# Folding the pooling group's output matrix into the input projection of a hybrid decoder block

## The chip, the cores and the metric

The kernel runs on the 8 cores of one Trainium2 chip. Each core takes 2048 of the 16384 tokens (batch 2 x 8192) in two groups of 1024, and no core talks to another. The metric is the time of one execution on the device, in microseconds, of the slowest core.

## The reference

The block works on x of 8192 tokens x 1024 channels, twice. Cut to what matters:

```python
h = rmsnorm(x, g_pre_mix) * (1 + sc1) + sh1            # sc1, sh1 = parts of c @ w_ada + b_ada
u_pool, u_x, u_b, u_c, z_a, z_b = split(h @ w_in)       # six times 1024 columns
pg  = causal_multiscale_pool(u_pool)                    # 4 groups of 256 channels, windows 2, 4, 8, 16:
                                                        # mean over the last w tokens, minus u_pool itself
y_a = einsum('bsgc,gcd->bsgd', pg, w_pool) * pool_scale # per group a 256 x 256 product
y_b = (u_b * causal_dwconv(u_c * u_x, conv_w, conv_b)) @ w_bout
x   = x + gt1 * rmsnorm((sigmoid(z_a) * y_a + sigmoid(z_b) * y_b) @ w_o, g_post_mix)
h   = rmsnorm(x, g_pre_ffn) * (1 + sc2) + sh2
gate, val = split(causal_dwconv(h @ w_up, ...))         # 2 x 2816 columns
x   = x + gt2 * rmsnorm((gelu(gate) * val) @ w_down, g_post_ffn)
```

The pooling works along tokens, one channel at a time, and `w_pool` mixes the channels of one group at one token. So the two can change places, and then `w_pool` can be multiplied into the columns of `w_in` that make `u_pool`.

## The kernel before

Channels lie on the 128 partitions, tokens along the free axis. A group `g` (0 or 1) has 1024 tokens and a halo of 17, 1041 columns in all, in three tiles `n` of 357, 342 and 342 columns (`TB`). A product makes one output chunk `c` of 128 channels for one tile: 8 matmuls over the 1024 input channels, gathered in one of 8 PSUM banks. `take` hands the banks out in turn, and the matmuls of group number i wait until group i-8 has been read out.

Every engine has its order written out by hand. TensorE, for each g: `P` (the pooled projection, chunks 0 to 7), `ZA` (the gate of the pooled branch), the products `wp` with `w_pool` (two matmuls per chunk and tile, on the pooled values `pg`), then `UX`, `UC`, `UB` (the convolution branch, chunk by chunk), `ZB` with `BO` and `WO`, and then the feed-forward part `up` and `down`. In group 0 the `P` products start before the shift `sh1` is known: `plain` makes h without the shift, and `shifted` makes it with the shift for all that comes later. (In the pooled value the shift cancels, as the mean minus the value itself.) The products `ada` (c times `w_ada`) are single-column matmuls put in between.

ScalarE reads `P` out of PSUM into U (`u_evac`, L632), takes the sigmoid of `ZA` (`sig_a`, L640) and does half of the squares and norms. VectorE forms the window sums (`window_part` in group 0, `window_sums` in group 1: one add of the shifted array for each doubling of the window, L996 and L1024, then one subtract, L1001, L1009, L1033), and `merge_a` (L1043) multiplies each `wp` bank by the scale and the sigmoid. In group 0 a `wp` product waits for two chunks of window sums, and `sig_a` of chunk c waits for the merge of chunk c-3.

Weights come from DRAM as float32 and are cast to bf16 on the way by GpSimd's DMA queue, in blocks of 128 x 2048 (`w_down`: 128 x 1408), into a ring of 13 slots in the fixed order of `ring_plan`. The load of entry i waits until the last product that reads entry i-13 has ended (`final_group`). At the start that queue carries the three tiles of x too: `load(0)`, `load(1)` and four `w_ada` blocks first, then `P` blocks 0 and 1, `load(2)`, `P` blocks 2 and 3, and four more `w_ada` blocks.

The start of group 0 on TensorE is `ones(1, 0, 0)`, `ones(1, 0, 1)` (the sums of squares), `ada` 4 to 7, and then `P`. VectorE's `norm_first` multiplies x by the root of a tile, ahead of `plain`.

The last tile of group 1 is done in two halves of 171 tokens (`LO`, `HI`, `LAST`). Its result is added in place into X, whose rows hold 8 pieces of 342 columns, and SyncE stores it in one piece for the first half and two for the second (L1415, L1418); each run of contiguous bytes is 171 floats, 684 bytes.

Of the kernel before, what the change touches and what calls it, by code (L numbers as in the profile page):

```python
# [11 lines left out]
D = 1024  # L12
# [58 lines left out]
def ring_plan():  # L71

    plan = [(("ada", j), "w_ada", j, 2048) for j in (4, 5, 6, 7)]
    plan += [(("P", 0, p), "w_in", p, 2048) for p in range(4)]
    plan += [(("ada", j), "w_ada", j, 2048) for j in range(4)]
    for p in range(4):
        plan.append((("ZA", 0, p), "w_in", 16 + p, 2048))
        if p == 0:
            plan.append((("WP", 0), "w_pool", 0, 2048))
        if p >= 2:  # L80
            plan += [(("ada", 2 * p + i), "w_ada", 2 * p + i, 2048) for i in (4, 5)]
    for g in range(NG):
        for p in range(4) if g > 0 else ():
            plan.append((("P", g, p), "w_in", p, 2048))
            if p == 1:
                plan.append((("WP", g), "w_pool", 0, 2048))
            plan.append((("ZA", g, p), "w_in", 16 + p, 2048))
        for b in range(4):
            plan.append((("UX", g, b), "w_in", 4 + b, 2048))
            plan.append((("UC", g, b), "w_in", 12 + b, 2048))  # L90
            if g == 0:
                plan.append((("ada", 12 + 2 * b), "w_ada", 12 + 2 * b, 2048))
            plan.append((("UB", g, b), "w_in", 8 + b, 2048))
            if g == 0:
                plan.append((("ada", 13 + 2 * b), "w_ada", 13 + 2 * b, 2048))
        for b in range(4):
            plan.append((("ZB", g, b), "w_in", 20 + b, 2048))
            plan.append((("BO", g, b), "w_bout", b, 2048))
# [16 lines left out]
def final_group(tag):  # L115

    kind, x = tag[0], tag[1:]
    if kind == "ada":
        return ("ada", x[0])
    g = x[0]  # L120
    if kind == "WP":
        return ("wp", g, 7, NTILE - 1)
# [9 lines left out]
def emit(known):  # L132
    nc = bass.Bass("TRN2", target_bir_lowering=False)

    def dram(name, shape):
        return nc.dram_tensor(name, shape, F32, kind="ExternalInput").ap()

    dr = {"w_ada": dram("w_ada", [24, 128, 2048]), "w_in": dram("w_in", [24, 128, 2048]),
          "w_pool": dram("w_pool", [1, 128, 2048]), "w_bout": dram("w_bout", [4, 128, 2048]),
          "w_o": dram("w_o", [4, 128, 2048]), "w_up": dram("w_up", [22, 128, 2048]),  # L140
          "w_down": dram("w_down", [16, 128, 1408])}
    xT = dram("xT", [NG, 128, NCH * NT])
# [6 lines left out]
    with ExitStack() as es:  # L149
# [12 lines left out]
        SA = buf("aS", F32, 45320 // 4)  # L162
# [69 lines left out]
        U = [area(G, 16416 + 4164 * s, NT) for s in range(2)]  # L232
        PA = [area(G, 24744 + 4164 * s, NT) for s in range(2)]
        PB = [area(G, 33072 + 4164 * s, NT) for s in range(2)]
        PG = [[area(TA, 2052 * k, NM, BF16) for k in range(2)], [area(SQ4, 2052 * k, NM, BF16) for k in range(2)]]
# [3 lines left out]
        U0 = [area(G, 4164 * c, NT) for c in range(NCH)]  # L239
        P0 = [area(G, 33312 + 4164 * s, NT) for s in range(2)]  # L240
        PG0 = [area(TA, 2052 * c, NM, BF16) for c in range(4)] + [area(SQ4, 2052 * c, NM, BF16) for c in range(2)]
        SIGA = [area(SA, 33312 + 1368 * i, 342) for i in range(8)] + [area(TA, 8208, 342)]
        TC = [area(SA, 44256 + 68 * s, CW) for s in range(2)]

# [18 lines left out]

        OF = area(SA, 0, NCH * NO)
# [6 lines left out]
        def pg(g, c):  # L271
            return PG0[c % 6] if g == 0 else PG[c // 2 % 2][c % 2]

# [31 lines left out]
        UE, PL, PGR, SG, MG = sem("u"), sem("pool"), sem("pg"), sem("sig"), sem("mrg")  # L305
        UXE, VE, AC, CV, QE = sem("ux"), sem("v"), sem("acc"), sem("conv"), sem("q")
# [8 lines left out]
        FREED = {"ada": CT, "ss": RSX, "p": UE, "za": SG, "wp": MG, "ux": UXE, "uc": VE, "ub": QE, "zb": SG,  # L315
# [23 lines left out]
        def _(e):  # L339
            def take(*name):  # L340

                i = len(groups)
                if i >= 8:
                    old = groups[i - 8]
                    s = of_dn(*old[1:]) if old[0] == "dn" else FREED[old[0]]
# [31 lines left out]
            def proj(kind, g, c, n, first):  # L377

                if n == 0 and c % 2 == 0:
                    loaded((kind, g, c // 2))  # L380
# [3 lines left out]
            def wp(g, p):  # L384

                if p == 0:
                    loaded(("WP", g))
                e.wait_ge(*PGR.at(g, 2 * p))
                e.wait_ge(*PGR.at(g, 2 * p + 1))
                for mm in range(2):  # L390
                    for n in range(NTILE):
                        run(("wp", g, 2 * p + mm, n), wide(n, XM),
                            [(wt(("WP", g), 2 * p + kk, mm), part(pg(g, 2 * p + kk), n, XM)) for kk in range(2)])
# [50 lines left out]

            e.wait_ge(*INIT.at("ones"))
            ones(1, 0, 0)
            ones(1, 0, 1)
            e.wait_ge(*CT.at("ctb"))
            for j in range(4, 8):
                ada(j)  # L450
            for g in range(NG):

                if g == 0:


                    for p in range(4):
                        for n in range(2):
# [4 lines left out]
                            proj("P", g, 2 * p + 1, n, 0)  # L462
                        if p == 1:
# [8 lines left out]
                    for p in range(4):  # L472
# [8 lines left out]
                        if p < 3:  # L481
                            wp(g, p)
# [3 lines left out]
                else:  # L486
# [9 lines left out]
                    for p in range(1, 4):  # L496
# [3 lines left out]
                        for n in range(NTILE):  # L500
                            proj("ZA", g, 2 * p, n, XM)
                        wp(g, p - 1)
                        for n in range(NTILE):
                            proj("ZA", g, 2 * p + 1, n, XM)

                for c in range(NCH + 1):
                    if c < NCH:
# [4 lines left out]
                        if c == 0:  # L512
                            wp(g, 3)
# [83 lines left out]
        def _(e):  # L597
# [31 lines left out]
            def u_evac(g, c, n):  # L629
                e.wait_ge(*FULL.at("p", g, c, n))  # L630
                u = U0[c] if g == 0 else U[c % 2]
                e.activation(part(u, n, 0), bank("p", g, c, n)[:, 0:wide(n, 0)],  # L632
                             AF.Copy).then_inc(*UE.on("p", g, c, n))

            def sig_a(g, c, n):
                e.wait_ge(*FULL.at("za", g, c, n))
                if c >= 3:
                    e.wait_ge(*MG.at("wp", g, c - 3, n))
                w = wide(n, XM)
                e.activation(SIGA[3 * (c % 3) + n][:, 0:w], bank("za", g, c, n)[:, 0:w],  # L640
                             AF.Sigmoid).then_inc(*SG.on("za", g, c, n))

# [105 lines left out]
            squares1(0, 0)  # L748
            squares1(0, 1)
            rs(1, 0, 0, RS0[0])  # L750
            rs(1, 0, 1, RS0[1])
            e.wait_ge(*DERS.at("a1"))
            plain(0)
            plain(1)
            for g in range(NG):

                if g == 0:
                    for p in range(4):
                        for n in range(2):
                            u_evac(g, 2 * p, n)  # L760
                            if (p, n) == (1, 0):
                                squares1(0, 2)
                            u_evac(g, 2 * p + 1, n)
# [17 lines left out]
                else:  # L781
# [9 lines left out]
                    for p in range(1, 4):  # L791
                        for c in (2 * p, 2 * p + 1):
                            e.wait_ge(*PGR.at(g, c - 2))
# [123 lines left out]
        def _(e):  # L917
# [6 lines left out]
            def tt_free(which, g, n, c):  # L924
# [3 lines left out]
                else:  # L928
# [3 lines left out]
                    elif which == 2 and g == 0:  # L932
                        e.wait_ge(*FULL.at("wp", 0, NCH - 1, NTILE - 1))
# [49 lines left out]
            def window_part(c, k):  # L983
# [4 lines left out]
                b, hi = (0, TB[2]) if k == 0 else (TB[2] + 1 - 16, NT)  # L988
                src, out = U0[c], pg(0, c)
                e.wait_ge(*UE.at("p", 0, c, 1 + k))  # L990
                for st in range(p + 1):
                    dst = P0[taken[0] % 2]
# [4 lines left out]
                                    ALU.add).then_inc(*PL.on(0, c, k, st))  # L997
                    e.wait_ge(*PL.at(0, c, k, st))
                    src = dst
                if k == 1:  # L1000
                    e.scalar_tensor_tensor(out[:, TB[2] - XM:NM], src[:, TB[2]:NT], 1.0 / w, U0[c][:, TB[2]:NT],  # L1001
                                           ALU.mult, ALU.subtract).then_inc(*PGR.on(0, c))
                    return
                if c >= 6:
                    e.wait_ge(*FULL.at("wp", 0, 1, NTILE - 1))

                e.tensor_tensor(TC[s][:, :], src[:, XM:XM + CW], TAB[:, (1 + p) * CW:(2 + p) * CW],
# [506 lines left out]
```

## Time and profile before

| | |
|---|---|
| median of 3 runs | 1017.18 us (1016.85 to 1017.84) |
| the profiled execution, its own time | 1018.03 us |
| its span on the slowest core (core 3) | 1016.5 us (cores: 1014.3 to 1016.5) |
| mean granted TensorE clock, by core | 0.988 to 0.995 |
| TensorE busy | 968.1 us, 95%, 7030 matmuls |
| VectorE busy | 679.2 us, 67% |
| ScalarE busy | 528.5 us, 52% |
| DMA written on the core's side | 104.45 MB, mean 103 GB/s |

The span runs from the first to the last instruction of a core; the execution's own time holds 1.5 us more. Busy matmuls overlap in the trace (one is shown with 306 ns where the next starts 146 ns later), so counts times the spacing of starts give TensorE's time, not counts times durations.

### The profile page before, as it was taken

The page shows a single profiled execution, that of the slowest core. Times are in us where ns is not written, and L with a number is a line of the kernel's source. Part 1 is how long each engine was busy: PE and PEld are TensorE (multiplying, and loading weights), DVE is VectorE, ACT ScalarE, POOL GpSimd, SP SyncE. Part 2 cuts the span into 40 slices and gives each one's busy share as a digit, 9 for nine tenths or more (in the row PEclk, how much of TensorE's full clock was granted, in tenths as well). Part 3 has the DMA queues.
Part 4 walks back from the last instruction along what each step waited for, and adds up shares of the span by engine and source line. Part 5 has one row for each costly group of instructions (what it writes and reads, how often), then busy time and mean ns, then how long its engine had stood idle before and what let it go on. Part 6 is the DMA issues. An engine that isn't in the chain of part 4 may idle for free.

```text
span 1016.5 us, 19907 instructions; the slowest of 8 cores (1014.3 to 1016.5 us)
## 1 busy us (share of the span) xinstructions
PE 968.1 (95%) x7030; PEld 650.0 (64%) x7030; DVE 679.2 (67%) x1020; ACT 528.5 (52%) x980; POOL 90.5 (9%) x175
## 2 busy tenths in 40 slices
PE   2799999999999999999999999999999999999994
PEld 1466666666666666666666666666666666666674
DVE  3589744535755998994378774553675599899156
ACT  2462222135577888864455322213557788885222
POOL 3020211100101011001010010000010100000000
PEclk9999999999999999999999999999999999999998
DMA  9999499901864776328589749440185463331225
GB/s 197 196 169 154 65 169 171 168 11 23 120 109 60 113 113 87 56 32 152 118 155 175 240 93 168 72 84 2 21 130 99 66 111 55 57 59 30 43 52 116
DMA packets 30336, 104.45 MB, mean 103 GB/s; under 512 B 3232, under 2 KB 7456, under 8 KB 28704
## 3 DMA queue, kind: packets, MB, share of 16 engines
q0 software_dynamic: 24336, 86.06, 52.8%
q1 hardware_dynamic: 5904, 17.12, 6.1%
q8 instruction: 59, 0.97, 0.4%
q14 instruction: 37, 0.30, 0.1%
HBM read 176.57 MB, written 8.39 MB: 182 GB/s over the span
## 4 chain that ended last, share of the span: by engine, by line
PE 87%; DVE 4%; DMA 4%; issue 2%; ACT 2%; DVEq 0%; POOL 0%; ACTq 0%; SPq 0%; POOLq 0%
PE ps L357 74%; PE ps L425 12%; DMA ring<-w_ada 2%; DMA aS<-xT 1%; DVE aG L996 1%; PE ps L365 1%; DVE aT L951 1%; DVE aS L1063 0%; DVE aS L1052 0%; DVE aG L1043 0%; ACT aH L626 0%; DVE aH L1126 0%; ACT L602 0%; ACT L649 0%; ACT aH L745 0%
## 5 line engine op out<-in xcount | busy, mean ns | idle before, releaser
L357 PE MATMUL ps<-aH,ring 128*128 128x342 bf16 (+1 forms) x4416 | 658.6, 309 | 7.2 <-ACT aH L739 3.1
L357 PEld LDWEIGHTS ps<-aH,ring 128*128 128x128 bf16 x4416 | 427.6, 97 | 223.7 <-issue 8.6
L425 PE MATMUL ps<-aG,ring 128*128 128x342 bf16 (+2 forms) x1166 | 154.9, 294 | 0.0
L425 PEld LDWEIGHTS ps<-aG,ring 128*128 128x128 bf16 x1166 | 108.5, 97 | 45.1
L357 PE MATMUL ps<-aG,ring 128*128 128x342 bf16 x768 | 119.0, 307 | 2.8 <-ACT aS L649 1.9
L357 PEld LDWEIGHTS ps<-aG,ring 128*128 128x128 bf16 x768 | 74.0, 97 | 41.1 <-issue 4.1
L661 ACT ACTIVATE aS<-ps 128x342 f32<-128x342 f32 x156 | 62.4, 456 | 29.3 <-PE ps L357 29.1
L1258 DVE TENSOR_TENSOR aS<-ps,aS 128x342 f32<-128x342 f32 (+1 forms) x48 | 24.7, 515 | 49.8 <-PE ps L357 49.6
L649 ACT ACTIVATE aS<-ps 128x342 f32<-128x342 f32 x48 | 21.0, 458 | 68.4 <-PE ps L357 64.8
L661 ACT ACTIVATE aG<-ps 128x342 f32<-128x342 f32 x108 | 44.0, 455 | 22.5 <-PE ps L357 22.3
L807 ACT ACTIVATE aS<-ps 128x342 f32<-128x342 f32 (+1 forms) x48 | 21.9, 457 | 62.7 <-PE ps L357 62.7
L1063 DVE TENSOR_TENSOR aS<-aS,aT 128x342 f32<-128x342 f32 (+1 forms) x88 | 44.1, 507 | 14.7 <-ACT aT L605 14.5
L1091 DVE COPY aS<-ps 128x342 f32<-128x342 f32 (+2 forms) x26 | 12.3, 477 | 57.5 <-PE ps L425 57.5
L812 ACT ACTIVATE aS<-aS,prm_s 128x1026 f32<-128x1026 f32 x16 | 19.9, 1244 | 59.2 <-DVE aS L1258 59.2
L1067 DVE SCALAR_TENSOR_TENSOR aX<-aS,der,aX 128x342 f32<-128x342 f32 (+1 forms) x88 | 49.0, 567 | 0.0
L1365 POOL DMA_DIRECT2D ring<-w_up x44 | 23.2, 528 | 274.4 <-PE ps L357 268.4
L1052 DVE TENSOR_TENSOR aS<-ps,aS 128x342 f32<-128x342 f32 x48 | 24.6, 512 | 34.3 <-PE ps L357 28.4
L1115 DVE SCALAR_TENSOR_TENSOR aS<-aS,prm_s 128x1024 f32<-128x1024 f32 x36 | 44.6, 1278 | 2.3 <-ACT aS L675 2.3
L1365 POOL DMA_DIRECT2D ring<-w_in x48 | 26.2, 554 | 208.5 <-PE ps L357 95.2
L1119 DVE SCALAR_TENSOR_TENSOR aS<-aS,prm_s 128x1024 f32<-128x1024 f32 x36 | 44.5, 1277 | 0.0
L357 PE MATMUL ps<-aH,ones 128*128 128x342 bf16 (+1 forms) x144 | 26.2, 329 | 17.6 <-ACT aH L626 16.5
L675 ACT ACTIVATE aS<-aS,prm_s 128x1024 f32<-128x1024 f32 x36 | 42.7, 1240 | 0.0
(92 smaller groups left out, 928.7 us busy)
## 6 DMA issues: line engine op xcount, KB each, us to landing
ring<-w_in POOLq DMA_DIRECT2D x48, 512.0 KB, 18.2
ring<-w_up POOLq DMA_DIRECT2D x44, 512.0 KB, 9.6
ring<-w_ada POOLq DMA_DIRECT2D x24, 512.0 KB, 22.6
ring<-w_down POOLq DMA_DIRECT2D x32, 352.0 KB, 5.2
yT<-aX SPq DMA_DIRECT2D x3, 1368.0 KB, 10.6
ring<-w_bout POOLq DMA_DIRECT2D x8, 512.0 KB, 13.4
ring<-w_o POOLq DMA_DIRECT2D x8, 512.0 KB, 8.2
aX<-xT POOLq DMA_DIRECT2D x2, 1368.0 KB, 23.7
```

Source lines behind the costliest of these rows:

```text
L357: m = e.matmul(ps[:, 0:cols], l, r, start=i == 0, stop=i == len(pairs) - 1)
L425: m = e.matmul(ps[:, 0:wide(n, XO)], wd(g, c, f), gb(f, n), start=f == 0, stop=f == NFF - 1)
L661: e.activation(part(RR[s][v], n, XM), bank("up", g, f, v, n)[:, 0:wide(n, XM)], AF.Copy).then_inc(*RE.on("up", g, f, v, n))
L675: e.activation(AA[f % 3][v][:, :], RR[RSLOT[f]][v][:, 2:2 + NO], AF.Identity, bias=prm(C_FB + ch), scale=prm(C_FW + 88 + ch)).then_inc(*A0 ...
L807: e.activation(part(UX[c % 2], n, XV), bank("ux", g, c, n)[:, 0:wide(n, XV)], AF.Copy).then_inc(*UXE.on("ux", g, c, n))
L1052: e.tensor_tensor(TMPB[i % 2][:, 0:w], bank("bo", g, n, c)[:, 0:w], SIGB[i % 4][:, 0:w], ALU.mult).then_inc(*BM.on("bo", g, n, c))
L1063: e.tensor_tensor(ov(c), ov(c), rst[:, 0:w], ALU.mult).then_inc(*ON.on(which, g, n, c))
L1067: e.scalar_tensor_tensor(x, ov(c - 1), der(scol + c - 1), x, ALU.mult, ALU.add).then_inc(*XR.on(which, g, n, c - 1))
L1115: e.scalar_tensor_tensor(a[:, :], r[:, 1:1 + NO], prm(C_FW + 44 + ch), a[:, :], ALU.mult, ALU.add).then_inc(*A1.on(g, f, v, 1))
L1119: e.scalar_tensor_tensor(a[:, :], r[:, 0:NO], prm(C_FW + ch), a[:, :], ALU.mult, ALU.add).then_inc(*A1.on(g, f, v))
L1258: e.tensor_tensor(part(VV[s], n, XV), bank("uc", g, c, n)[:, 0:wide(n, XV)], part(UX[s], n, XV), ALU.mult).then_inc(*VE.on("uc", g, c, n))
L1365: e.dma_start(out=RING[s][:, 0:cols], in_=dr[wname][b]).then_inc(*WL[s].on(tag, by=16))
```

## The change

- Once, at the start, `fold(p)` computes for each group p the product of `w_in`'s pooled columns and `w_pool`: `w_pT` (those columns, transposed by the host in layout alone) is the stationary side, `w_pool` the moving one, 16 matmuls of 256 columns for each p. ScalarE and VectorE (`fold_evac`; VectorE takes two of four banks for p = 0 and 1) copy the result as bf16 into four ring slots, where group 0's `P` reads it. SyncE stores the four slots to DRAM (`w_fold`), and group 1 loads its `P` weights from there as bf16.
- All `wp` products are gone. U has eight buffers in both groups; the pooled value is written over U, and `merge_a` is one instruction of 1026 columns for each chunk, on SBUF, in place of three of 342 from PSUM.
- At the start GpSimd's queue has `load(0)`, `w_ada` 4 to 7, `load(1)`, `w_pool`, T0, T1, `load(2)`, T2, T3, `w_ada` 0 to 3. The slots of the folded blocks take no load.
- `ones(1, 0, 1)` now comes behind `ada` 7, ScalarE takes the first tile's root and squares in another order, and VectorE has `norm_first(0)` ahead of `square1(0, 1)` and the copies of `fold_evac(0)` behind `norm_first(1)`.
- TensorE gets 134 matmuls of 128 columns whose result is not used (`idle`), between and behind the first `ada` products.
- The last tile's two halves are written to buffers of their own (`FIN`) and stored in four pieces, each contiguous on both sides (2736 bytes for each partition).

```diff
@@ ring_plan
-    plan += [(("P", 0, p), "w_in", p, 2048) for p in range(4)]
+    plan.append((("WP",), "w_pool", 0, 2048))
+    for p in range(4):
+        plan += [(("T", p), "w_pT", p, 2048), (("P", 0, p), None, p, 2048)]
...
-            plan.append((("P", g, p), "w_in", p, 2048))
-            if p == 1:
-                plan.append((("WP", g), "w_pool", 0, 2048))
+            plan.append((("P", g, p), "w_fold", p, 2048))
@@ TensorE
+            def fold(p):
+                if p == 0:
+                    loaded(("WP",))
+                loaded(("T", p))
+                t, w = RING[slot["T", p]], RING[slot["WP",]]
+                for i in range(4):
+                    ps = take("fold", p, i)
+                    for k in range(2):
+                        for j in range(2):
+                            lo = 1024 * j + 128 * (2 * i + k)
+                            m = e.matmul(ps[:, 256 * k:256 * k + 256], t[:, lo:lo + 128],
+                                         w[:, 256 * (2 * p + j):256 * (2 * p + j) + 256], start=j == 0, stop=j == 1)
+                    m.then_inc(*FULL.on("fold", p, i))
...
+            def idle(count):
+                for _ in range(count):
+                    e.matmul(PS[7][:, 0:128], ONES[:, :], ONES[:, :], start=True, stop=True)
             ones(1, 0, 0)
-            ones(1, 0, 1)
             e.wait_ge(*CT.at("ctb"))
             for j in range(4, 8):
                 ada(j)
+                idle(22 if j < 7 else 44)
+            ones(1, 0, 1)
+            idle(24)
...
+                    fold(0)
                     for p in range(4):
                         for n in range(2):
...
                             proj("P", g, 2 * p, n, 0)
                             proj("P", g, 2 * p + 1, n, 0)
+                            if n == 0 and p < 3:
+                                fold(p + 1)
...
-                        if p < 3:
-                            wp(g, p)
@@ ScalarE
             squares1(0, 0)
+            rs(1, 0, 0, RS0[0])
             squares1(0, 1)
-            rs(1, 0, 0, RS0[0])
-            rs(1, 0, 1, RS0[1])
             e.wait_ge(*DERS.at("a1"))
             plain(0)
+            rs(1, 0, 1, RS0[1])
+            fold_evac(0)
             plain(1)
@@ VectorE
             def merge_a(g, p):
+                for c in (2 * p, 2 * p + 1):
+                    e.wait_ge(*SG.at("za", g, c, NTILE - 1))
+                    e.wait_ge(*PGR.at(g, c, 1 if g == 0 else None))
+                    if c >= 1:
+                        e.wait_ge(*MG.at("a", g, c // 2))
+                    e.scalar_tensor_tensor(MRG[:, c * NM:(c + 1) * NM], U[c][:, 0:NM], prm(C_PSC + c),
+                                           siga(g, c)[:, :], ALU.mult, ALU.mult).then_inc(*MG.on("a", g, c))
...
             square1(0, 0)
+            norm_first(0)
             square1(0, 1)
-            norm_first(0)
-            norm_first(1)
             for j in range(4, 8):
                 ada(j)
...
             plain(0)
+            norm_first(1)
+            fold_evac(0)
+            e.wait_ge(*XN.at(1, 0, 1, NCH - 1))
             plain(1)
+            fold_evac(1)
@@ SyncE
+            e.wait_ge(*WFA.at("fold", 3, 3))
+            for p in range(4):
+                e.wait_ge(*WFA.at("fold", p, 2 if p < 2 else 3))
+                if p < 2:
+                    e.wait_ge(*WFD.at("fold", p, 3))
+                e.dma_start(out=dr["w_fold"][p], in_=RING[slot["P", 0, p]][:, :]).then_inc(*WST[p].on(by=16))
...
+            for n in (3, 4):
+                for k in range(2):
+                    lo = NCH * (TB[2] - XO) + 4 * 171 * (2 * (n - 3) + k)
+                    e.wait_ge(*XR.at(4, 1, n, 4 * k + 3))
+                    e.dma_start(out=yT[1][:, lo:lo + 4 * 171],
+                                in_=FIN[n, k][:, :]).then_inc(*ST[2].on(*((1,) if (n, k) == (4, 1) else (1, n, k)), by=16))
```

## Rows read from the trace of the kernel before

**Rows 1.** The page: busy time of each engine, and the chain by engine.

```profile
PE 968.1 (95%) x7030; PEld 650.0 (64%) x7030; DVE 679.2 (67%) x1020; ACT 528.5 (52%) x980; POOL 90.5 (9%) x175
...
PE 87%; DVE 4%; DMA 4%; issue 2%; ACT 2%; DVEq 0%; POOL 0%; ACTq 0%; SPq 0%; POOLq 0%
```

**Rows 2.** Waits of PE, whole run: us in total, times, longest.

```profile
PE ps L357 <- ACT aH L739: 3.1, 1, 3.1
PE ps L357 <- DVE aG L1043: 2.1, 2, 1.6
...
PE ps L357 <- DVE aQ L1098: 1.9, 1, 1.9
```

**Rows 3.** Timeline of PE, group 0: start, us, line, operation.

```profile
15.03 2.54 PE L357 MATMUL ps<-aH,ones 128*128 128x357 bf16 x8 [15.03 <-ACT aH L626]
...
32.48 12.22 PE L357 MATMUL ps<-aH,ring 128*128 128x357 bf16 x64 [3.10 <-ACT aH L739]
...
62.66 3.65 PE L357 MATMUL ps<-aH,ring 128*128 128x342 bf16 x24
...
66.72 4.82 PE L357 MATMUL ps<-aH,ring 128*128 128x342 bf16 x32 [0.40 <-DVE aH L974]
...
104.27 7.16 PE L357 MATMUL ps<-aH,ring 128*128 128x344 bf16 x48
...
111.26 1.91 PE L357 MATMUL ps<-aT,ring 128*128 128x342 bf16 x12
```

**Rows 4.** Issues at 2.4, 4.8, 4.8 and 6.0 us; last number is us to landing.

```profile
aX<-xT POOLq DMA_DIRECT2D x1, 1368.0 KB, 14.2
ring<-w_ada POOLq DMA_DIRECT2D x1, 512.0 KB, 24.2
ring<-w_in POOLq DMA_DIRECT2D x1, 512.0 KB, 27.1
...
aX<-xT POOLq DMA_DIRECT2D x1, 1368.0 KB, 33.2
```

**Rows 5.** Timeline of the start on ACT and DVE, and the PSUM copies by shape.

```profile
16.48 1.62 ACT L626 ACTIVATE aH<-aX 128x342 bf16<-128x342 f32 x4 [1.71 <-DMA aX<-xT]
...
20.97 0.55 ACT L602 ACTIVATE aT<-ps,epsb 128x342 f32<-128x342 f32 x1 [1.82 <-PE ps L357]
...
30.08 3.93 ACT L739 ACTIVATE aH<-aS,der 128x357 bf16<-128x357 f32 x8 [7.98 <-DVE der L1197]
...
19.25 7.01 DVE L964 TENSOR_TENSOR aS<-aX,aT 128x357 f32<-128x357 f32 x16 [0.97 <-ACT aT L605]
...
L1091 DVE COPY aS<-ps x26: 325/512/517, 462.3 to 1002.2; 128x342 f32<-128x342 f32 x13, 128x340 f32<-128x340 f32 x8, 128x171 f32<-128x171 f32 x5
```

**Rows 6.** DVE in group 0: four window adds, and an instruction of 1026 columns on SBUF.

```profile
90.84 3.82 DVE L996 TENSOR_TENSOR aG<-aG 128x698 f32<-128x698 f32 x4
...
L1263 DVE SCALAR_TENSOR_TENSOR aS<-aS,prm_s x16: 1274/1288/1291, 115.1 to 670.1; 128x1026 f32<-128x1026 f32 x16
```

**Rows 7.** Timeline of DVE, group 1: end of the norm, first product with UC.

```profile
543.52 1.05 DVE L1067 SCALAR_TENSOR_TENSOR aX<-aS,der,aX 128x342 f32<-128x342 f32 x2
...
594.09 0.52 DVE L1258 TENSOR_TENSOR aS<-ps,aS 128x344 f32<-128x344 f32 x1
```

**Rows 8.** The end: SyncE's issues, landings (1368 KB at 997.2, 342 KB, 8 KB at 1.1), packets.

```profile
1007.72 1.16 SPq L1418 DMA_DIRECT2D yT<-aX  x2
...
yT<-aX SPq DMA_DIRECT2D x1, 1368.0 KB, 6.4
yT<-aX SPq DMA_DIRECT2D x2, 342.0 KB, 7.4
ctf<-cT SPq DMA_DIRECT2D x1, 8.0 KB, 2.5
...
DMA packets 869, 0.58 MB, mean 116 GB/s; under 512 B 24, under 2 KB 869, under 8 KB 869
```

**Rows 9.** A store of SyncE issued at about 515 us, beside weight loads; us to landing.

```profile
yT<-aX SPq DMA_DIRECT2D x1, 1360.0 KB, 37.7
```

More of the change, by code:

```diff
@@ L161, in emit @@
         G = buf("aG", F32, 45056 // 4)
[L162 removed]
+        SA = buf("aS", F32, 45760 // 4)
         TA = buf("aT", F32, 9876 // 4)
@@ L379, in proj @@
                 if n == 0 and c % 2 == 0:
-                    loaded((kind, g, c // 2))
+                    if kind == "P" and g == 0:
+                        e.wait_ge(*WFA.at("fold", c // 2, 2 if c < 4 else 3))
+                        if c < 4:
+                            e.wait_ge(*WFD.at("fold", c // 2, 3))
+                    else:
+                        loaded((kind, g, c // 2))
                 name = (kind.lower(), g, n, c) if kind == "ZB" else (kind.lower(), g, c, n)
                 run(name, wide(n, first), [(wt((kind, g, c // 2), k, c % 2), hv(k, n, first)) for k in range(8)])
-            def wp(g, p):
+            def fold(p):
                 if p == 0:
[L387 to L393, printed above, removed]
+                    loaded(("WP",))
[9 more added lines that the diff above has]
+                    m.then_inc(*FULL.on("fold", p, i))
             def bo(g, n, c):
@@ L636, in sig_a, with fold_evac @@
                 e.wait_ge(*FULL.at("za", g, c, n))
[L637 to L640, printed above, removed]
+                k = 6 if g == 0 else 3
+                if c >= k and n == 0:
+                    e.wait_ge(*MG.at("a", g, c - k))
+                e.activation(part(siga(g, c), n, XM), bank("za", g, c, n)[:, 0:wide(n, XM)],
                              AF.Sigmoid).then_inc(*SG.on("za", g, c, n))
+            def fold_evac(p):
+                for i in range(4):
+                    if not by_dve(p, i):
+                        e.wait_ge(*FULL.at("fold", p, i))
+                        e.activation(RING[slot["P", 0, p]][:, 512 * i:512 * i + 512], bank("fold", p, i)[:, :],
+                                     AF.Copy).then_inc(*WFA.on("fold", p, i))
             def sig_b(g, n, c):
@@ new lines, in window_sums, with fold_evac @@
+                e.scalar_tensor_tensor(U[c][:, first - XM:hi - XM], src[:, first:hi], 1.0 / w, U[c][:, first:hi],
+                                       ALU.mult, ALU.subtract).then_inc(*PGR.on(g, c, k))
+            def fold_evac(p):
+                for i in (1, 3):
+                    e.wait_ge(*FULL.at("fold", p, i))
+                    e.tensor_copy(RING[slot["P", 0, p]][:, 512 * i:512 * i + 512],
+                                  bank("fold", p, i)[:, :]).then_inc(*WFD.on("fold", p, i))
```

218 lines of the change are left out of this document (92 added, 126 removed).

## The prediction

> **What bounds the kernel now.** I read the page first. TensorE is busy for 95% of the span and holds 87% of the chain that ended last [rows 1]. Then the waits of TensorE: in the whole run they are few and short [rows 2]. So a matmul taken out of the dense stretches is worth its spacing, and what stands in between is the start, one stretch of group 0 that VectorE holds up, and the end. These three I read in the timeline.
>
> The start: the first `P` matmul runs at 32.48 us, behind `w_ada`'s fourth block, which lands at 4.8 + 24.2 = 29.0 [rows 3, 4]. GpSimd's queue is the bound there. From the landings, an x tile costs 4.5 us of queue and a weight block 3.0: `P` block 0 lands at 31.9, and x tile 2, with one more weight block ahead of it, at 39.2 [rows 4].
>
> The spacing of starts gives TensorE's price: 48 matmuls from 104.27 to 111.26, 145.6 ns for 342 columns, or 0.426 ns a column [rows 3]. The first 64 of `P` take 12.2 us where 64 x 152 ns (357 columns) are 9.7: about 16 of them ran at 1.2 GHz, 297 ns each, though the granted clock of that stretch reads 1.00. So did the eight at 15.03 (2.54 us) [rows 3]. What lay before was a few short products with waits between them.
>
> **The change part by part.**
>
> *Start of `P`.* The new order puts x tile 1 behind four `w_ada` blocks. Tile 0 keeps its 11.8. The weight blocks move ahead by the tile's 4.5 us, the fourth to about 24.3, and tile 1 to 28.7 (the same bytes as before). `w_pool` lands at 31.7, T0 at 34.7, T1 at 37.7, tile 2 at 42.2, T2 at 45.2, T3 at 48.2.
>
> Now VectorE has `square1(0, 1)` ahead of the `ada` readouts, so everything stands behind tile 1: squares of 1.6 to 1.8 us to 30.5 [rows 5], readouts and scale 0.9, so `plain(0)` on ScalarE runs from 31.4 to 33.4 (8 in 3.93 us, here 4 [rows 5]). ScalarE takes tile 1's root after it: two steps of 0.55 [rows 5], to 34.6. `norm_first(1)` on VectorE: 8 x 0.44 = 3.5 us (16 in 7.01 [rows 5]), to 38.1. Behind it stand the two PSUM copies of `fold_evac(0)`. A copy of 512 columns is not in the trace. The rows have 0.33 us for 171 columns and 0.51 for 342 [rows 5]; on that line 512 are 0.64, and the bounds are 0.51 (a copy cheaper than its size) and 1.0 (three of 171). I take 0.64, so 1.3 us, and `P` starts at 39.4, not 32.5: +6.9. With the bounds +6.6 to +7.6; tile 1 a microsecond either way moves it as much. `fold(0)` itself (34.7 to 36.5) is hidden under `norm_first(1)`. It would cost 1.7 us if that cover were gone.
>
> *Folds 1 to 3* lie in the dense stretch: 48 matmuls x 256 columns x 0.426 = +5.2 us. T1 is there before it is wanted (42), T2 too (48.5), T3 too (56). The copies (ScalarE 4 x 0.6 for p = 2, 3) fit under the 2.3 us of `P` products behind each fold and the next ones' banks.
>
> *The fillers* fill gaps on TensorE that are waits anyway: 22 x 53 ns = 1.2 us at 2.4 GHz, 2.3 at 1.2, less than the 3.0 us between two `w_ada` landings. The 44 end near 27.3, before tile 1. Cost nothing; without the cover 134 x 53 = 7 us. If TensorE is then at 2.4 GHz when `P` begins, they give back the 2.4 us worked out above. Between the end of `fold(0)` and `P` there is a gap of 2.9 us, and before that one of 3.2. The row before `P` now has a gap of 3.10, but behind single-column products, not behind dense ones [rows 3]; in the rest of the run TensorE comes back from a gap of 1.9 us [rows 2] at full spacing. So bounds 0 and 2.4; I take -2.4, the nearer case.
>
> *`wp` in group 0.* 48 matmuls x 145.6 = -7.0 us (36 of them before `UX`, 12 after; these are the x12 rows [rows 3]). VectorE's waits go too: -2.1 [rows 2]. What holds the `ZA` products now is only PSUM readout by ScalarE, and `sig_a` waits six chunks back.
>
> *Is VectorE late?* `P` ends near 76 (39.4 + 33.8 as before [rows 3], -2.4, +5.2), `shifted(2)` on VectorE near 78. The shift needs `ada` 0 to 3, whose products stand where they stood; their blocks land by 60, wanted at 70.5. Then VectorE has: two window sums of the widest kind at 5.0 us (4 adds in 3.82 [rows 6] and some 1.2 of the rest), eight second parts (half the columns, half the price) of 2 x 1.1, 2 x 1.6, 2 x 2.3, 2 x 3.0, eight merges of 1.29 [rows 6], 0.6 of `ada`. Sum 36.8 us, so it takes up `UC` at 115. TensorE reaches `UX` at 76 + 28.0 (192 matmuls) + 1.6 + 0.7 = 106.5 and ends `UC(0)` at 113.5; the first bank that it wants back from VectorE is for `UC(1)`'s second tile, 118.5. Slack 3 us. It used to have `merge_a(3)` in this place as well. In group 1 VectorE starts them at 544.5, ends at 588.6 by the same prices (1.3 for an add of all columns), and used to reach the product with `UC` at 594.09 [rows 7], while TensorE comes 5.2 us sooner: no wait.
>
> *`wp` in group 1*: 48 x 145.6 = -7.0; the x12 product of [rows 3] stands there four times too. `P` weights from `w_fold` are half the bytes to read.
>
> *The stores of `w_fold`*, 2 MB on SyncE's queue from about 60.5. Loads into the slots of `P` wait for them, and everything behind in GpSimd's order (`ZA` 2, `w_ada` 8, 9, `ZA` 3, `UX` 0...). A store beside weight loads took 37.7 us for 1024 pieces in flight [rows 9]; these have 128 each, 512 in all, so some 19 us: landed by 80. `UX` block 0 is then loaded by 94 and wanted at 106.5. Hidden, with 12 us to spare.
>
> *The end.* The last two stores took 7.4 us to land, 342 KB each in pieces of 684 bytes; in that stretch the engines moved 116 GB/s. The 1368 KB store of tile 1, contiguous for each partition, landed in 6.4 us, and 8 KB take 2.5 [rows 8]. So fixed 2.5, and (6.4 - 2.5) x 342 / 1368 = 1.0: 3.5 us, -3.9. Bounds: nothing, and 7.4 - 2.5 = -4.9. I take -3.8, for the four issues of SyncE now in a row (0.6 us each [rows 8]). Here a rule of the Trainium skill speaks against the change: "DMA: Bandwidth & Descriptors", Specifications, puts the smallest transfer for full rate at 512 bytes, so 684-byte pieces would already run at it and the end would stay as it is, a sum of -6.3 in place of -10.1. The row of 116 GB/s does not bear this out for stores to DRAM.
>
> **Sum**, against the profiled execution's span of 1016.5: +6.9 + 5.2 - 2.4 - 7.0 - 2.1 + 0.1 (the `ZA` start) = +0.7 for group 0, -7.0 for group 1, -3.8 at the end: -10.1. Span 1006.4, own time 1018.0 - 10.1 = 1007.9; the median of the runs lies 0.85 below the profiled execution's time, so 1007.1, rounded 1007.0. What can be told from no change is about 0.2%, 2 us.
>
> **Rivals.**
> - *TensorE is still at 1.2 GHz when `P` begins* (gap of 3 us). For it: the 3.10 us gap before `P` now. Against: dense work before the gap. -7.7, 1009.4. If `fold(0)` runs so as well it takes 3.4 us and ends at 38.1, still under `norm_first(1)`. 17%.
> - *The last store gains nothing* (latency, or the rule above): 1010.8. Against: 116 GB/s in [rows 8]. 8%.
> - *The start slips more*: copies slow, or banks and ring copies collide in the `P` stretch, 2 to 5 us: 1009 to 1012. 12%.
> - *The start slips less* (tile 1 sooner, or root and copies overlap better): 2 us, 1005. 10%.
> - *The stores of `w_fold` starve the ring* (the other side). Each microsecond past about 94 at which the last one lands is one that `UX` block 0 comes late. At 37.7 us as in [rows 9] it lands at 98 and costs 4. To be slower than before by 2 us it would have to cost 12, so land after 106, 45 us from issue, longer than any store here. 4%.
> - *No change within 2 us*: the same mechanism half as bad. 3%.
> - The forecast, 1005.5 to 1008.5: 46%.
>
> The range 1003.5 to 1011.5 takes in the cold start, the store without gain and most of a slip. Faster 0.93, same 0.03, slower 0.04.
>
> **What would show it.** First `P` matmul at 39.4 us, spaced 152 ns; no wait of TensorE for VectorE in group 0; `UX` of group 0 near 106.5; group 1's `P` to `UX` shorter by 5.2 and the last `wp` by 1.7; last landing 3.5 us after its issue. Wrong if `P` starts past 42, if TensorE waits for the ring between 60 and 110, or if VectorE's merges hold a bank.

## The result, and the profile after

The changed kernel takes 1010.2 us (median of 4 runs, 1009.35 to 1011.25), the kernel before 1017.5 in the same comparison: a ratio of 0.9928, 95% interval 0.9914 to 0.9941, so 7.3 us less, with 6.0 to 8.8 in the interval. The forecast was 1007.0, or 10.1 less, with a range of 1003.5 to 1011.5. The time lies in the range, near its upper end. The profiled execution took 1009.35 us with a span of 1007.8, against 1018.03 and 1016.5: 8.7 less by the profile. In some executions, of any of these kernels, the cores of one die run longer at a lower granted clock than those of the other, so where the experiments say "by the undisturbed die", the number is the median over the executions of the median span of the four cores of a die that was not slowed.

The page has the matmuls at 7132, 102 more than before (-96 of `wp`, +64 of the folds, +134 fillers), and the same 96% of the span.

```profile
span 1007.8 us, 20010 instructions; the slowest of 8 cores (1005.2 to 1007.8 us)
...
PE 968.6 (96%) x7132; PEld 655.5 (65%) x7132; DVE 678.5 (67%) x992; ACT 534.8 (53%) x992; POOL 89.8 (9%) x174
```

TensorE's waits over the whole run (us in total, times, longest), to be read beside [rows 2]. `L1043` is gone, as forecast, and two names are new: the copy of a fold (L1044) and `mod` (L1006), the readout of the `ada` products.

```profile
PE ps L365 <- DVE aH L950: 4.4, 1, 4.4
PE ps L373 <- DVE mod L1006: 1.9, 2, 1.4
...
PE ps L365 <- DVE ring L1044: 1.8, 1, 1.8
```

The timeline of TensorE, group 0, answers to [rows 3] (start, us, line, operation). This is core 1, the slowest.

```profile
32.66 2.44 PE L365 MATMUL ps<-aH,ones 128*128 128x342 bf16 x8 [4.40 <-DVE aH L950]
34.89 2.77 PE L465 MATMUL ps<-ones 128*128 128x128 bf16 x24
37.45 2.08 PE L408 MATMUL ps<-ring 128*128 128x256 bf16 x16
41.36 2.60 PE L365 MATMUL ps<-aH,ring 128*128 128x357 bf16 x16 [1.83 <-DVE ring L1044]
43.79 1.91 PE L408 MATMUL ps<-ring 128*128 128x256 bf16 x16
...
78.29 4.82 PE L365 MATMUL ps<-aH,ring 128*128 128x342 bf16 x32 [0.40 <-DVE aH L1002]
...
109.19 0.94 PE L373 MATMUL ps<-ctb,ring 128*128 128x1 bf16 x32 [1.45 <-DVE mod L1006]
109.99 7.16 PE L365 MATMUL ps<-aH,ring 128*128 128x344 bf16 x48
117.63 0.54 PE L373 MATMUL ps<-ctb,ring 128*128 128x1 bf16 x16 [0.48 <-DVE mod L1006]
118.03 7.16 PE L365 MATMUL ps<-aH,ring 128*128 128x344 bf16 x48
```

`P` begins at 41.36 and its first 16 matmuls take 2.43 us, 152 ns each, up to the fold behind them. A fold takes 1.75. `UX` begins at 109.99, and the second round of the convolution branch at 118.03, where it was 113.41 before: 4.6 us later. The row of before:

```profile
113.41 10.65 PE L357 MATMUL ps<-aH,ring 128*128 128x344 bf16 x72
```

In group 1 the matmuls run through: one row of TensorE's timeline from 539.76 on (the view ends at 606 us), where four `wp` products stood between. The first two rows are of the changed kernel, the last two of the kernel before.

```profile
539.76 66.44 PE L365 MATMUL ps<-aH,ring 128*128 128x342 bf16 x453 [1.36 <-ACT aG L652]
...
999.95 0.77 PE L365 MATMUL ps<-aQ,ones 128*128 128x171 bf16 x8 [1.90 <-DVE aQ L1107]
...
535.87 16.56 PE L357 MATMUL ps<-aH,ring 128*128 128x342 bf16 x112 [1.36 <-ACT aG L632]
...
1003.29 0.77 PE L357 MATMUL ps<-aQ,ones 128*128 128x171 bf16 x8 [1.90 <-DVE aQ L1098]
```

From the start of the first row to the last sum of squares it is 460.2 us; before it was 467.4. Group 1 gives 7.2.

At the end (to be read beside [rows 8]): what the DMA engines moved from 1003.4 us on, in 40 slices of 0.11 us, the packets by size, and the landing of the last two stores.

```profile
GB/s 0 0 0 0 0 0 0 0 0 0 0 0 0 0 0 0 274 373 398 448 398 398 398 398 398 398 398 398 373 373 398 373 125 50 0 0 0 0 0 0
DMA packets 288, 0.70 MB, mean 159 GB/s; under 512 B 32, under 2 KB 32, under 8 KB 288
...
yT<-aS SPq DMA_DIRECT2D x2, 342.0 KB, 2.3
```

The kernel before, from 1003 us on, in slices of 0.34 us (its last two stores are the ones from the 17th slice on):

```profile
GB/s 296 314 126 95 93 87 107 120 160 154 168 197 124 22 2 0 77 302 255 134 95 99 95 99 109 85 101 97 97 105 113 122 53 26 8 0 0 0 0 0
```

While they move the contiguous stores go at about 398 GB/s, and land 2.3 us after issue instead of 7.4. The 684-byte pieces of the kernel before begin at about 300 GB/s too, for some 0.7 us, and then go on at about 100; the 116 of [rows 8] is a mean over the stretch. From the end of VectorE's last instruction to the end of the span it is 2.7 us instead of 8.1:

```profile
1003.45 1.64 DVE L1170 TENSOR_TENSOR aS<-aS,aX 128x684 f32<-128x684 f32 x2
...
1006.78 1.64 DVE L1160 TENSOR_TENSOR aX<-aS,aX 128x684 f32<-128x684 f32 x2
```

### The profile page after: what moved, and what is told of

It reads as the page before. It is cut to its first block, busy times and chain, and to the rows that moved or that the text cites. A ratio compares the mean times of both kernels' runs of the same rounds, so it can differ in the third digit from the quotient of the medians.

```text
span 1007.8 us, 20010 instructions; the slowest of 8 cores (1005.2 to 1007.8 us)
## 1 busy us (share of the span) xinstructions
PE 968.6 (96%) x7132; PEld 655.5 (65%) x7132; DVE 678.5 (67%) x992; ACT 534.8 (53%) x992; POOL 89.8 (9%) x174
## 4 chain that ended last, share of the span: by engine, by line
PE 84%; DVE 6%; issue 4%; DMA 4%; ACT 2%; DVEq 0%; POOL 0%; ACTq 0%; SPq 0%; POOLq 0%
PE ps L365 72%; PE ps L442 11%; DMA aX<-xT 3%; DVE aG L1025 1%; DMA aS<-xT 1%; PE ps L373 1%; PE ps L408 1%; DVE aG L1053 0%; DVE aS L1124 0%; DVE aT L979 0%; DVE aS L1072 0%; DVE aS L1128 0%; ACT aH L647 0%; DVE aG L1329 0%; DVE aS L992 0%
## 5 line engine op out<-in xcount | busy, mean ns | idle before, releaser
L365 PEld LDWEIGHTS ps<-aG,ring 128*128 128x128 bf16 x768 | 73.9, 97 | 40.7 <-issue 3.7
L1025 DVE TENSOR_TENSOR aG<-aG 128x698 f32<-128x698 f32 (+11 forms) x60 | 52.8, 881 | 5.0 <-ACT aG L652 1.2
L733 ACT ACTIVATE aS<-ps 128x342 f32<-128x342 f32 (+2 forms) x27 | 11.5, 426 | 59.9 <-PE ps L442 59.9
```

The source lines that it names most:

```text
L365: m = e.matmul(ps[:, 0:cols], l, r, start=i == 0, stop=i == len(pairs) - 1)
L1025: e.tensor_tensor(dst[:, lo:hi], src[:, lo:hi], src[:, lo - sh:hi - sh], ALU.add).then_inc(*PL.on(g, c, k, st))
```

## The experiments

The kernels ran in three comparisons, each on a chip of its own and with the kernel before beside them: changed_again, old_store, no_fill and ada_early in the first, fin_only, ada_all, x1_first and all in the second, all_base, all_nofill, no_store and no_fold in the third. By the undisturbed die the kernel before has 1015.4, 1014.6 and 1014.7 us in them. It differs by up to 0.8, so differences by it are taken inside one comparison, or as what each kernel is below the kernel before beside it. A difference of under 1 us between two kernels is not clear of the scatter: over its executions the undisturbed die of one kernel ranges over 1.6 to 3.9 us.

**The base**, the changed kernel once more.

> The changed kernel once more, as the base for the other kernels of this comparison. The first measurement gave 7.3 us less than before, the two profiled executions 8.7 less. Expected 7 to 9 us less than before, whatever theory holds. First P product at 41.4 us again if the place of tile 1 in the queue sets it; nearer 39.5 if the first trace was an accident of the queue.

Measured 1007.6 by the undisturbed die, 7.8 less than before (1015.4). `P` began between 38.8 and 40.6 us on the eight cores. In the first trace it was 39.3 to 40.15 on seven cores and 41.36 on one, the slowest, which the profile shows. The 41.36 is one core's queue, as the second case of the expectation has it. The kernel before has 32.2 to 32.7 on all eight. One thing was not as in the first trace: two of the eight cores (2 and 6), with fillers and all, took 3.65 and 3.9 us for their first 16 matmuls of `P` where the others took 2.43.

**The end, undone and alone.**

> The changed kernel with the last tile added in place and stored as before: 684-byte pieces, three issues. Theory (piece length sets the landing): the last landing goes back from 2.5 us to 7.4, and the whole is 4.5 to 5.5 us slower than the changed kernel. Rival (684 bytes already run at full rate, the end is latency): within 1 us of the changed kernel.

```diff
-                        e.tensor_tensor(y, o, x, ALU.add)
+                        e.tensor_tensor(x, o, x, ALU.add)
```

With it SyncE stores from `X` in three stores, as before, in place of four from `FIN`.

1012.2 against 1007.6: +4.6. The landing of the last two stores on core 5 went from 2.3 to

```profile
yT<-aX SPq DMA_DIRECT2D x2, 342.0 KB, 5.8
```

with the rest of the kernel unchanged; the four cores of that die have 5.6 to 6.1, so it did not go all the way back to 7.4. From VectorE's last instruction to the end it is 7.1 us on the median core against 2.8, so 4.3 by the trace beside 4.6 by time. The rival that 684-byte pieces cost nothing falls. What changes with the length of the pieces is the buffer and the cut into three stores or four; these three were not tried apart.

> The kernel before with the last tile's four contiguous stores from buffers of their own and nothing else. Theory (the end is a term of its own): last landing 2.5 us after its issue instead of 7.4, 4.5 to 5.5 us less than before, the same as undoing it in the changed kernel costs (4.6 on the undisturbed die). Rival (part of it comes from the lighter DMA traffic of the fold): 3 us or less.

The other way round, the four contiguous stores put into the kernel before: 1014.7 us against 1018.8, ratio 0.9966 (0.9955 to 0.9977), and 1010.5 against 1014.6 by the undisturbed die. That is 4.1 less, under the 4.5 expected and over the rival's 3; the ratio gives 2.3 to 4.6. The end is a term of its own, worth 4.1 to 4.6 by time, a little less than the 5.4 that the traces of before and after show.

**The fillers.**

> The changed kernel without the 134 filler matmuls. Theory A (the fillers decide the clock at the first P product): the first 16 matmuls of P run at 297 ns again, 2.4 us slower than the changed kernel. Theory B (the sum of squares of tile 1 and fold(0) come right before P and bring the clock up by themselves, as the trace of the changed kernel has that sum at 1.2 GHz in spite of the 44 fillers ahead of it): P at 152 ns, within 0.5 us of the changed kernel. Theory C (at 1.2 GHz fold(0) ends late and the two VectorE copies with it): fold(0) near 36.4 to 39.8, P begins no later than 41.6.

```diff
-                for _ in range(count):
+                for _ in range(0 * count):
```

1008.5 against 1007.6: +0.9, which is not clear of the scatter and less than theory A asked. Without the fillers `P` ran its first 16 matmuls slowly on four of eight cores (3.8 to 4.7 us against 2.43), with them on two of eight in the base. Core 5's timeline, with `fold(0)` at 1.2 GHz as well:

```profile
34.98 3.57 PE L408 MATMUL ps<-ring 128*128 128x256 bf16 x16 [1.80 <-DMA ring<-w_pT]
39.60 4.91 PE L365 MATMUL ps<-aH,ring 128*128 128x357 bf16 x16 [1.05 <-DVE ring L1044]
```

`P` still begins where it did, as theory C said: `fold(0)` is hidden under `norm_first(1)`. But the fillers don't settle it in the changed kernel either. Over the five profiled kernels that share its start (the changed kernel, changed_again, old_store, ada_early, ada_all) 0, 2, 2, 4 and 4 of eight cores took 3.65 to 4.1 us there, 12 of 40, behind gaps of 2.4 to 3.0 us; others behind gaps as long took 2.43. A slow one is core 3 of ada_all:

```profile
34.98 1.91 PE L408 MATMUL ps<-ring 128*128 128x256 bf16 x16 [1.63 <-DMA ring<-w_pT]
39.34 4.23 PE L365 MATMUL ps<-aH,ring 128*128 128x357 bf16 x16 [2.45 <-DVE ring L1044]
```

**The banks of the single-column products.** In the changed kernel VectorE reads `ada` 8 and 9 behind `merge_a(2)`, at 108.89 us (L1006), while TensorE had been done with them since 100.6. Its timeline, start and us:

```profile
106.50 1.28 DVE L1053 SCALAR_TENSOR_TENSOR aG<-aG,prm_s,aT 128x1026 bf16<-128x1026 f32 x1
107.70 1.28 DVE L1053 SCALAR_TENSOR_TENSOR aG<-aG,prm_s,aQ 128x1026 bf16<-128x1026 f32 x1
108.89 0.22 DVE L1006 TENSOR_TENSOR mod<-ps,prm_s 128x2 f32<-128x2 f32 x2
```

`ada` 10 is the eighth group after `ada` 8 (six `ZA` groups and `ada` 9 between), and so wants its bank. On three of the eight cores (0, 3 and 7) the wait costs more than its own length: TensorE's granted clock falls behind it, and the 48 matmuls of `UX` take 8.6 to 8.7 us from the first to the next product, against 7.2 on the others (wait for `ada` 12 left out). Core 0, and its row of 110 to 112 us, where the last numbers are the granted clock, the DMA share and GB/s:

```profile
107.40 0.94 PE L373 MATMUL ps<-ctb,ring 128*128 128x1 bf16 x32 [1.63 <-DVE mod L1006]
108.20 8.82 PE L365 MATMUL ps<-aH,ring 128*128 128x344 bf16 x48
...
110.00:112.00 2.00, 2.00 (x9) 1.04 (x7) 1.76 (x4) 0.24 (x2) 0.00 (x0) 0.50 0.97 164
```

> The changed kernel with VectorE's readout of ada 8 and 9 ahead of merge_a(2) instead of behind it. Theory (the bank of ada 8 is the eighth before ada 10, and is read 9 us late): the wait of 1.45 us before ada 10 in group 0 is gone and the whole is 1 to 1.5 us faster than the changed kernel. Rival (what is gained at ada 10 is lost at ada 12, whose wait for VectorE was 0.48 us and grows, as VectorE has as much to do as before): faster by 0 to 0.5 us, with ada 12's wait at 1.5 us or more.

```diff
-                        merge_a(g, p)
                         if p == 2:
                             ada(8)
                             ada(9)
+                        merge_a(g, p)
```

1008.2 by the undisturbed die, not faster than 1007.6. The wait was gone before `ada` 10 and stood before `ada` 12, which wants the bank of `ada` 10 (core 5):

```profile
107.99 0.94 PE L373 MATMUL ps<-ctb,ring 128*128 128x1 bf16 x32
108.80 7.16 PE L365 MATMUL ps<-aH,ring 128*128 128x344 bf16 x48
118.18 0.54 PE L373 MATMUL ps<-ctb,ring 128*128 128x1 bf16 x16 [2.22 <-DVE mod L1006]
```

The theory falls and the rival holds: one readout moved only hands the wait on.

> The changed kernel with the readouts of ada 8 and 9 ahead of merge_a(2) and those of ada 10 and 11 ahead of merge_a(3), so that 2.6 us of merges stand behind the readout that ada 12's bank waits for. Theory (the wait moved from ada 10 to ada 12 when only 8 and 9 were read sooner): no wait for mod left, 1.5 to 2 us faster than the changed kernel. Rival (VectorE is late as a whole and takes up UC late, so the wait moves on to a bank of UC): waits for mod gone, a wait for the product with UC of 1 us or more in their place, under 0.5 us faster.

```diff
-                        if p == 2:
-                            ada(8)
-                            ada(9)
+                        if p >= 2:
+                            ada(2 * p + 4)
+                            ada(2 * p + 5)
+                        merge_a(g, p)
...
-                    ada(10)
-                    ada(11)
```

1008.4 us (three executions), ratio 0.9899 (0.9885 to 0.9914), 10.3 less than before; by the undisturbed die 1004.8, 9.8 less. The changed kernel had 7.3 and 7.8, so ada_all gains 2.0 to 3.0 on it, the theory's 1.5 to 2 or somewhat more. No wait for `mod` is left on any core, and VectorE's lateness does not surface at a bank of `UC`. From the start of `P` to `ada` 12 it is 73.9 us on the cores that start fast, where the changed kernel had 76.3 or, on the three cores whose clock fell, 77.3; not one of the 16 cores of ada_all and all shows that fall of the clock. Core 1:

```profile
107.86 0.94 PE L373 MATMUL ps<-ctb,ring 128*128 128x1 bf16 x32
108.66 7.16 PE L365 MATMUL ps<-aH,ring 128*128 128x344 bf16 x48
115.67 0.54 PE L373 MATMUL ps<-ctb,ring 128*128 128x1 bf16 x16
```

**The order of the start.**

> The changed kernel with the start in the old order: tile 1 of x ahead of the four w_ada blocks on GpSimd's queue, its sum of squares ahead of ada on TensorE, its root and norm_first(1) ahead of the shift's readouts, so that nothing but fold(0) and its two copies stands between T0's landing and P. Theory (what made P 2 us later than predicted, and 7 to 9 later than before, is tile 1 landing at 30.7 and the chain behind it): T0 lands near 35 to 36.3, fold(0) 1.8 us, last copy 0.9, P begins at 37.0 to 38.5 instead of 39.5 to 41.4; 2.5 to 3.5 us faster than the changed kernel. Rival (T0's landing sets it anyway and the order is idle detail): P within 1 us of the changed kernel's. Second rival (VectorE's sum of work up to ada 12 sets group 0): P sooner, the waits of TensorE for mod longer, less than 1.5 us faster as a whole.

```diff
             load(0)
+            load(1)
...
-                if plan[i][0] == ("WP",):
-                    load(1)
...
             ones(1, 0, 0)
+            ones(1, 0, 1)
...
-            ones(1, 0, 1)
             idle(24)
```

With it ScalarE takes `rs(1, 0, 1)` ahead of its wait for the shift's scale, and VectorE both squares and both `norm_first` first, and `fold_evac(0)` right behind `plain(0)`.

1008.8 us, ratio 0.9903 (0.9888 to 0.9917), 9.9 less than before; by the undisturbed die 1005.3, 9.2 less. Beside the changed kernel's 7.3 and 7.8 that is a gain of 1.5 to 2.6, under or at the low end of the theory. `P` begins at 37.2 to 38.5, about 2.2 sooner. All eight cores have their first 16 matmuls of `P` at 2.43 us; the gap before them is 1.05. The waits for `mod` stayed as they were (1.6 to 2.2 us, as in the changed kernel) and did not grow, so the second rival does not hold: from `P` to `ada` 12 it is again 76.3 us, or 77.3 on the cores whose clock fell behind the wait, and the 2.2 us arrive whole. Cores 2 and 3, which ended last, have 78.9: they lost 2.6 us to a fall of the clock inside the dense products from 48 us on (last section).

> x1_first with VectorE's readouts of ada 8 and 9 ahead of merge_a(2) and those of ada 10 and 11 ahead of merge_a(3). Theory (both causes of the miss, the late tile and the banks of ada 8 and 10, are additive): the waits for mod are gone, group 0 is 4.5 to 5.5 us shorter than in the changed kernel, and the whole is 11.5 to 13 us less than before. Rival (the banks are no cost by themselves, VectorE is late and the next bank that it holds takes the wait over): within 0.5 us of x1_first.

1005.0 us (4 runs, 1004.2 to 1007.0), ratio 0.9871 (0.9857 to 0.9885), 13.1 less than before by the ratio; by the undisturbed die 1001.9, which is 3.4 less than x1_first and 2.9 less than ada_all in the same comparison. The two gains over the changed kernel by the ratios, 2.6 and 3.0, add up to 5.6, and 5.8 was measured. The rival falls.

```profile
35.59 1.91 PE L408 MATMUL ps<-ring 128*128 128x256 bf16 x16 [2.01 <-DMA ring<-w_pT]
38.55 2.60 PE L365 MATMUL ps<-aH,ring 128*128 128x357 bf16 x16 [1.05 <-DVE ring L1044]
...
105.42 7.16 PE L365 MATMUL ps<-aH,ring 128*128 128x344 bf16 x48
112.44 0.54 PE L373 MATMUL ps<-ctb,ring 128*128 128x1 bf16 x16
```

**What the fold, the stores and the fillers cost in that kernel.**

> The kernel called all once more, as the base for the other three. It was 13 us less than before; the same again, within 1.5.

1002.3 by the undisturbed die, 12.4 less than before.

> all without its 134 filler matmuls. In all, the gap between fold(0) and P is 1.05 us on every core and P ran at 152 ns on 8 of 8 cores. Theory (the fillers right before fold(0) bring the clock up in time, and in this order there is no sum of squares there to do it instead): fold(0) takes 3.4 to 3.6 us instead of 1.9, and P begins 1.5 us later and runs its first matmuls at 297 ns on most cores; 2 to 4 us slower than all. Rival (fold(0) is the warm-up by itself): fold(0) longer, P at 152 ns, under 1.7 us slower.

1004.3 by the undisturbed die: +2.0. In its trace (an execution of 1033.16 us, all cores at a mean clock of 0.969 to 0.981) `P` begins 1.6 us later, as `fold(0)` takes 3.2 to 3.6 us instead of 1.9, and takes 4.35 to 4.67 us for its first 16 on five of eight cores, behind the same gap of 1.05 us. Here the fillers earn their place. The cost is at the low end of the theory.

> all without the four stores of w_fold and the waits for them; group 1 loads unmultiplied float32 columns instead, so the product with w_pool is left out of group 1. Theory (the stores are hidden): within 0.7 us of all. Rival (they slow the ring from 60 to 80 us and group 1 gains from its bf16 loads): 1 us or more either way.

1002.4: +0.1, no difference. The stores of `w_fold` are hidden. In the changed kernel they land 9.9 to 15.0 us after their issue, and GpSimd's queue waits 12.6 us for them, yet no wait of TensorE for the ring follows.

> all without folding at all: P of both groups reads the unmultiplied columns straight from the ring, w_pool is neither loaded nor multiplied in, nothing is stored. It leaves the product with w_pool out of the whole. It shows what the fold costs at the start. Theory (price of the fold = later start of P, 37.7 against 32.5, plus folds 1 to 3 at 1.74 us each): P at 32.3 to 32.8, 9.5 to 10.5 us faster than all. Rival (VectorE's window sums and merges set the pace up to the products with UC, and take the gain back): 5 to 8 us faster than all, with new waits of TensorE for VectorE between 85 and 110.

999.7: only 2.6 less, less than even the rival's 5 to 8. TensorE's timeline on core 5:

```profile
34.20 9.69 PE L362 MATMUL ps<-aH,ring 128*128 128x357 bf16 x64
...
56.01 5.98 PE L362 MATMUL ps<-aH,ring 128*128 128x342 bf16 x40 [1.43 <-ACT aG L641]
...
70.80 22.79 PE L362 MATMUL ps<-aH,ring 128*128 128x342 bf16 x144 [3.72 <-DVE aH L988]
```

`P` begins at 34.2, held up by the fillers (68 matmuls in 3.96 us from 30.4), and without the folds it then ends early, but `ZA` waits 3.7 us for the mask of the shifted h. VectorE gets to it late: six first window sums stand ahead of the readout of `ada` 0 to 3, which VectorE takes up at 66.8 though TensorE was done with them at 63.4. So the fold at the start costs 2.6 us net, where folds 1 to 3 take 5.25 us (3 x 1.75) and `P` on this core starts 3.9 us later in all_base. What that leaves, 6.5 us, is largely taken back by waits like the 3.7 us for VectorE; I did not add it up. The wait is in the other place, between 65 and 71, than the rival had it.

## Why the prediction was right or wrong, point by point

- **Start of `P`, +6.9.** Seven of eight cores had +6.9 to +7.7 over the kernel before; the slowest core had +8.9, as its tile 1 landed at 30.7 instead of 28.7. The eight cores have +7.4 in the middle. The chain was the one forecast: squares, readouts, root, `norm_first(1)` (36.42 to 39.9), and two copies in 1.28 us (forecast 1.3).
- **Folds 1 to 3, +5.2.** Right: 1.75 us each. (The price of 0.426 ns a column divides by 342 where the row has 344 columns; it is 0.423, which moves no term by 0.1.)
- **Fillers and clock, -2.4.** In the first trace the 2.43 us for 16 matmuls show it, on 8 of 8 cores, and that was luck: over five profiled kernels with this start 12 of 40 cores lost it, two of eight in changed_again, which is the same kernel. And the size was one core's. Its 64 took 12.07 us where 9.7 were due; the other cores had 10.9 to 11.9, so 1.75 is the middle of the eight. In the changed kernel the fillers themselves are worth 0.9 us, not clear of the scatter. With dense fillers up to 2.0 us ahead of `fold(0)` and a gap of 1.05 us behind it no core lost the clock (32 of 32 in x1_first, all, all_base and no_store). Neither does it alone: the fillers with gaps of 1.5 to 3.0 us lost it on 12 of 40, the gap of 1.05 without the fillers on five of eight.
- **`wp` in group 0, -7.0, and VectorE's waits, -2.1.** Both went. The step that failed is the next one: "the first bank that it wants back from VectorE is for `UC(1)`'s second tile, 118.5. Slack 3 us", and with it `UX` at 106.5. I counted the readouts of `ada` 8 to 11 as VectorE's work but not as holders of banks. The first bank wanted from VectorE was that of `ada` 8, at 107.7, and the next that of `ada` 10, before `ada` 12. Together they cost 1.9 us of shown waits, and 2.4 to 3.4 us of the way from `P` to `ada` 12, as the clock fell behind the wait on three cores; ada_early and ada_all show that both have to be moved. `UX` began at 108.0 to 110.0. (The sum that gave 106.5 adds up to 106.3.) The prediction had said that no wait of TensorE for VectorE would show in group 0, and this one does.
- **`wp` in group 1, -7.0.** Measured -7.2, with no new wait.
- **The stores of `w_fold`, 0.** Right, +0.1 by no_store. They landed by about 77 instead of 80.
- **The end, -3.8.** By the trace -5.4, by time 4.1 to 4.6. The direction was right and the size small. The term that was too large is the fixed part: 2.5 us, read from a transfer of 8 KB that is a load and not a store, is more than the 2.3 us that a whole store of 342 KB took. The variable part was near: 0.9 us at 398 GB/s beside the 1.0 forecast. The rule of the Trainium skill ("DMA: Bandwidth & Descriptors", Specifications, full rate from 512 bytes) does not hold for these stores to DRAM: a mean of 116 GB/s with 684-byte pieces, 398 while moving with 2736.
- **Sum.** Group 0 was to be +0.7 and was +4.6 at `UX`'s second round (+3.9 by 535 us); group 1 -7.2; the end -5.4: -8.7 on the profiled cores. Of the 3.2 to 3.9 us missed in group 0, 2.0 are the landing of tile 1 on that core, 1.9 the two banks. The end gave 1.6 back. The 0.7 us come back at group 1's sums of squares. Up to `down` of group 0 the changed kernel is still 4.65 us behind (445.54 against 440.89). It then waits 0.52 us for ScalarE at the sum of tile 0, and does not wait at tile 1's, where the kernel before waited 1.50:

```profile
478.34 1.38 PE L365 MATMUL ps<-aH,ones 128*128 128x357 bf16 x8 [0.52 <-ACT aH L647]
...
497.92 1.32 PE L357 MATMUL ps<-aH,ones 128*128 128x342 bf16 x8 [1.50 <-ACT aH L626]
```

By the runs it is 7.3, 2.8 short of the forecast. An estimate from the middle of the eight cores agrees: `P` 0.4 us later than forecast (39.84), 2.4 for the banks, 0.65 less from the clock (1.75 in place of 2.4), and 0.3 to 0.8 more from the end, so 2.7 to 3.2 short.

What stays open: why a core's tile 1 lands up to 2 us later than another's in the same queue order, why, of cores with the same start and the same gap, some have the full clock for `P` and some not, and why the three old stores take 8.2 us from VectorE's last instruction in the kernel before (median core) and 7.1 in old_store, so that the end is worth 1 us less by time than the traces of before and after show.

## What to carry to other kernels

When PSUM banks go round in turn, list every group by its number, the tiny ones too: a product of one column holds its bank as long as a large one, and its cheap readout belongs ahead of long VectorE work, and all of such readouts together, or the wait only moves on. Such a wait can cost more than its length: here the clock fell behind it on 10 of 24 cores. Before one stage is shortened, ask which engine is next: here taking the fold away altogether gave 2.6 us, since VectorE was nearly as late. Look at all cores, and at the same kernel twice, before a gain of 2 us at one spot is put down to the change: the clock at `P` differed from core to core on the same code. And give a last store, which nothing hides, a buffer whose rows are contiguous on both sides.

## What the runs showed of the hardware that I had not expected

- Two stores of 342 KB in runs of 684 bytes moved at about 300 GB/s for 0.7 us and then at about 100 (the kernel before), and landed in 5.6 to 7.4 us; in runs of 2736 bytes they moved at 398 GB/s and landed in 2.3 to 2.8.
- A wait of 1.6 us in front of the single-column products (L1006) was followed on 10 of 24 cores (the changed kernel, changed_again, x1_first) by a granted clock of 0.50, and 48 matmuls in 8.5 to 8.7 us. Without the wait (ada_all, all) 16 of 16 cores took 7.0 to 7.1.
- TensorE's clock after 44 dense fillers and a gap: the eight sums of squares then took 2.40 to 2.44 us (1.2 GHz; 1.32 is the same eight at full speed) on four cores of the changed kernel, behind gaps of 3.15 to 4.40 us, and 1.32 to 1.97 on the other four, behind gaps of 1.77 to 3.93, on the same code. The granted clock in the rows was 0.90 from 27 to 32 us and 0.50 from 32 to 37 on the core shown:

```profile
27.00:32.00 5.00, 1.25 (x23) 1.08 (x20) 1.28 (x4) 1.29 (x4) 0.00 (x0) 0.90 1.04 189
32.00:37.00 5.00, 4.34 (x28) 3.30 (x29) 2.88 (x13) 3.35 (x7) 0.00 (x0) 0.50 1.05 204
```

- The granted clock can read 1.00 while matmuls run at 297 ns: in no_fill, core 5, it reads 1.00 in every stretch of 2 us from 34 to 44 us, with 4.73 us for the first 16 of `P`. The spacing tells more than the clock row.
- On two cores of x1_first (2 and 3) the granted clock fell to 0.84 from 48 to 58 us and 0.91 from 58 to 72 in a dense stretch, with TensorE busy throughout from 38 us on. Core 3:

```profile
48.00:58.00 10.00, 10.00 (x66) 6.78 (x65) 7.87 (x17) 6.12 (x13) 0.00 (x0) 0.84 1.03 170
```
